# Low rows first, then each high row group against the weights' high and low half, in the expert pieces of a two-layer decoder

### Which function is being tuned?

```python
def swiglu(h, w_gate, w_up, w_down):
    return (jax.nn.silu(h @ w_gate) * (h @ w_up)) @ w_down

def moe_swiglu(h, router_w, w_gate, w_up, w_down):
    ...
    logits = jnp.dot(xf.astype(jnp.float32), router_w.astype(jnp.float32))
    top_logit, top_idx = lax.top_k(logits, TOP_K)
    gates = jax.nn.softmax(top_logit, axis=-1)
    ...                       # tokens sorted by expert into blocks of 128 rows
    yb = lax.map(expert_block, (buf.reshape(n_blocks, MOE_BLOCK, D), block_exp))
    y = yb.reshape(cap, D)[dest] * sorted_gate[:, None].astype(xf.dtype)
    out = jax.ops.segment_sum(y, sorted_tok, num_segments=n)
```

### What was edited?

In `expert_in` and `expert_down` the same 12 matmuls are issued in another order. Before: high rows with the high weights (4), low rows with the high weights (4), then the wait for `w_lo`, then high rows with the low weights (4). Now: low rows with the high weights (4), then the wait for `w_lo`, then for each group of high rows the matmul (in down pieces: the two matmuls) with the high weights and the one (the two) with the low weights. No instruction is added or dropped. The wait for `w_lo` stands before the fifth matmul of a piece and not before the ninth; those for `w_hi`, `ga_lo` and `eh_lo` stand at the piece's start as before, and `piece_used` is still given by the piece's last matmul. The other engines' programs are the same but for their line numbers.

```diff
@@ expert_in
                     for k in range(4):
-                        add(o, xe_hi[:, 4 * half + k, :], hi[:, k * CH:k * CH + CH], start=(half == 0 and k == 0))
-                    for k in range(4):
-                        add(o, xe_lo[:, 4 * half + k, :], hi[:, k * CH:k * CH + CH])
+                        add(o, xe_lo[:, 4 * half + k, :], hi[:, k * CH:k * CH + CH], start=(half == 0 and k == 0))
                     lo = low(n, b)
                     for k in range(4):
-                        last = add(o, xe_hi[:, 4 * half + k, :], lo[:, k * CH:k * CH + CH], stop=(half == 1 and k == 3))
+                        columns = slice(k * CH, k * CH + CH)
+                        add(o, xe_hi[:, 4 * half + k, :], hi[:, columns])
+                        last = add(o, xe_hi[:, 4 * half + k, :], lo[:, columns], stop=(half == 1 and k == 3))
                     last.then_inc(piece_used, 1)
@@ expert_down
                     for f in range(2):
                         for o in range(2):
-                            add(ps[:, 4 + o, :], he_hi[:, c % 2, 2 * half + f, :], hi[:, f * D + o * CH:f * D + o * CH + CH],
+                            add(ps[:, 4 + o, :], he_lo[:, c % 2, 2 * half + f, :], hi[:, f * D + o * CH:f * D + o * CH + CH],
                                 start=(c == 0 and half == 0 and f == 0))
-                    for f in range(2):
-                        for o in range(2):
-                            add(ps[:, 4 + o, :], he_lo[:, c % 2, 2 * half + f, :], hi[:, f * D + o * CH:f * D + o * CH + CH])
                     lo = low(n, b)
                     for f in range(2):
-                        for o in range(2):
-                            last = add(ps[:, 4 + o, :], he_hi[:, c % 2, 2 * half + f, :],
-                                       lo[:, f * D + o * CH:f * D + o * CH + CH], stop=(c == E_CH - 1 and half == 1 and f == 1))
+                        rows = he_hi[:, c % 2, 2 * half + f, :]
+                        for w in (hi, lo):
+                            for o in range(2):
+                                last = add(ps[:, 4 + o, :], rows, w[:, f * D + o * CH:f * D + o * CH + CH],
+                                           stop=(w is lo and c == E_CH - 1 and half == 1 and f == 1))
                     last.then_inc(piece_used, 1)
```

### What does the profiler show before the change?

One profiled execution on the slowest core, in us unless ns is written; L12 is line 12 of the kernel. 1 busy time (PEld: TensorE's weight loads), 2 busy tenths in 40 slices (PEclk: granted clock), 3 DMA queues, 4 the chain that ended last, 5 costly groups with the idle time before them and its releaser, 6 DMA issues.

```text
span 1402.6 us, 19224 instructions
## 1 busy us (share of the span) xinstructions
PE 1386.5 (99%) x7367; PEld 1181.9 (84%) x7367; DVE 1138.9 (81%) x861; ACT 935.4 (67%) x752; POOL 36.5 (3%) x52
## 2 busy tenths in 40 slices
PE   8999999999999999999999999999999999999997
PEld 7888999889888888888888888888888888888885
DVE  5866665546857999988888888898888889889897
ACT  5565444345555777777877777777777777777775
POOL 0010000000010020000000000000000000001200
PEclk9999999999999999999999999999999999999998
DMA  9734985555434999999999999999999999999993
GB/s 335 261 120 131 394 326 201 182 178 187 156 99 158 346 399 393 396 394 397 373 395 385 365 386 391 379 367 390 393 350 396 382 370 387 393 375 362 395 395 120
DMA packets 190910, 448.85 MB, mean 320 GB/s; under 512 B 8515, under 2 KB 11402, under 8 KB 190858
## 3 DMA queue, kind: packets, MB, share of 16 engines
q1 hardware_dynamic: 188890, 441.74, 85.8%
q0 software_dynamic: 1648, 5.78, 1.1%
q10 hardware_dynamic: 320, 0.60, 0.1%
HBM read 429.74 MB, written 18.36 MB: 319 GB/s over the span
## 4 chain that ended last, share of the span: by engine, by line
PE 98%; DVE 1%; ACT 0%; DMA 0%; issue 0%; DVEq 0%; ACTq 0%
PE ps L535 91%; PE ps L992 2%; PE ps L664 1%; PE ps L622 1%; PE ps L695 0%; PE ps L951 0%; PE ps L718 0%; PE ps L653 0%; DMA cst<-in_consts 0%; PE ps L540 0%; PE ps L683 0%; PE ps L962 0%; PE ps L678 0%; PE ps L684 0%; PE ps L665 0%; PE ps L606 0%
## 5 line engine op out<-in xcount | busy, mean ns | idle before, releaser
L385 DVE TENSOR_TENSOR w_lo<-raw,w_hi 128x2048 fp32r<-128x2048 f32 x401 | 915.0, 2291 | 184.6 <-ACT w_hi L380 183.6
L380 ACT ACTIVATE w_hi<-raw 128x2048 fp32r<-128x2048 f32 (+1 forms) x401 | 767.5, 1916 | 295.2 <-PE ps L535 292.5
L535 PE MATMUL ps<-w_hi,xe_hi 128*128 128x512 f32 x896 | 244.7, 395 | 0.0
L535 PE MATMUL ps<-w_hi,xe_lo 128*128 128x512 f32 x896 | 240.0, 390 | 0.0
L535 PE MATMUL ps<-w_lo,xe_hi 128*128 128x512 f32 x896 | 239.9, 389 | 0.0
L535 PEld LDWEIGHTS ps<-w_hi,xe_lo 128*128 128x128 f32 x896 | 168.2, 188 | 35.9
L535 PEld LDWEIGHTS ps<-w_lo,xe_hi 128*128 128x128 f32 x896 | 168.2, 188 | 35.5
L535 PEld LDWEIGHTS ps<-w_hi,xe_hi 128*128 128x128 f32 x896 | 164.6, 188 | 31.6
L535 PE MATMUL ps<-w_hi,he_hi 128*128 128x512 f32 x448 | 120.9, 391 | 0.0
L535 PE MATMUL ps<-w_lo,he_hi 128*128 128x512 f32 x448 | 120.3, 390 | 0.0
L535 PE MATMUL ps<-w_hi,he_lo 128*128 128x512 f32 x448 | 120.1, 389 | 0.0
(11 more groups left out here) (248 smaller groups left out, 961.5 us busy)
## 6 DMA issues: line engine op xcount, KB each, us to landing
raw<-in_expert_w_gate SPq DMA_DIRECT2D x112, 1024.0 KB, 7.6
raw<-in_expert_w_up SPq DMA_DIRECT2D x112, 1024.0 KB, 7.9
raw<-in_expert_w_down SPq DMA_DIRECT2D x112, 1024.0 KB, 7.7
raw<-in_w_in SPq DMA_DIRECT2D x24, 1024.0 KB, 6.5
raw<-in_dense_w_gate SPq DMA_DIRECT2D x11, 1024.0 KB, 6.9
raw<-in_dense_w_up SPq DMA_DIRECT2D x11, 1024.0 KB, 7.9
raw<-in_dense_w_down SPq DMA_DIRECT2D x11, 1024.0 KB, 5.0
raw<-in_w_out SPq DMA_DIRECT2D x8, 1024.0 KB, 5.3
```

Of the source, the lines that this page charges most:

```text
L380: nc.scalar.activation(half_of(w_hi, n, first), raw[:, n % RAW, first:PIECE], ACT.Copy).then_inc(hi_ready, 1)
L385: nc.vector.tensor_tensor(half_of(w_lo, n), raw[:, n % RAW, :], half_of(w_hi, n).bitcast(F32), ALU.subtract).then_inc(lo_ready, 1)
L535: return pe.matmul(o, stationary, moving, start=start, stop=stop, skip_group_check=True)
```

### What were the times without the change?

| | us |
|---|---|
| Median of 3 runs | 1404.3 (1404.04 to 1405.83) |
| Profiled execution, its own time | 1404.85 |
| Span of its trace | 1402.6 |
| TensorE busy in the span | 1386.5 (99%), 7367 matmuls |
| VectorE busy | 1138.9 (81%) |
| ScalarE busy | 935.4 (67%) |
| Expert part, 443.0 to 1390.6 in the span | 947.6 |
| Mean granted TensorE clock | 0.996 of full |

### What did the forecast say?

TensorE, busy 99% of the span and 98% of the last chain, was taken as the bound. The move counted 0 and four stalls 2.36 us, so 1404.3 + 2.36 = 1406.7 us; range 1404.0 to 1409.0.

### What happened to the run time?

The kernel needs nearly the same time, 0.19% more.

| | us |
|---|---|
| Median after, 20 runs | 1406.67 (1406.35 to 1408.55) |
| Median before, 20 runs beside it | 1404.12 (1403.84 to 1406.02) |
| Ratio | 1.0019, 95% interval 1.0013 to 1.0025 |
| Span of the profiled execution after | 1404.5 (before 1402.6) |

The change costs 2.55 us (1406.67 - 1404.12), 0.18%, and the interval of the ratio leaves out 1, so the cost is small but real. The forecast was 1406.7. Each kernel's runs fall in two groups about 1.8 us apart, and the median of 11 runs can fall in either. So the kernels are compared by lengths inside the expert part.

The account below looks back on a forecast made before the run.

Parts of the forecast that it names:

- The move itself costs nothing: In every piece, reordering the matmuls was put at 0: each costs 0.227 us in either place, a piece 2.72 us.
- the third: Rival: adjacent matmuls with the same rows run faster, at most 15 us gained, 1391.7 us; chance 0.07.
- the fourth rival: Switching between high and low weights costs, 1.6 us more at 1 ns each; chance 0.28 together with dearer handovers.
- Slack, not share: At each wait for `w_lo`, needed 0.91 us earlier, only pieces with slack under 1.07 us make TensorE late.
- The four places: Down pieces of chunks 2 and 5 (first block), 4 and 5 (last block): stalls of 0.57, 0.64, 0.58, 0.57 us.
- "hidden" rival: At the waits, slack has more room than thought; three or four stalls under 0.3, 1404.3 to 1405.3 us; chance 0.10.
- The price of a handover: At a late `w_lo`, the first matmul acts as if started 0.16 us after VectorE's end.
- The dearer 0.34: Rival: each late `w_lo` costs 0.34 us, not 0.16; sum 3.13, 1407.4 us; chance 0.28 together with costly alternation.
- The relief of the last place: Last block, chunk 5: VectorE, pushed back 0.24 us, gains 0.34, so slack is 0.48 and the stall 0.59 us.
- The sum: Four stalls in the first and last block add 0.57 + 0.64 + 0.58 + 0.57 = 2.36 us.
- A follower is covered by the stall ahead of it: The piece behind each stalled piece is under or near 1.07 us slack but adds nothing; a stall is paid once.

Follow-up runs that it names:

- e1: Kernel before with low rows first, then high rows with high weights, the wait for `w_lo` still ahead of the ninth matmul: 1404.28 us, ratio 0.9997.
- e2: Kernel before reordered: low rows, wait ahead of the fifth matmul, high rows with low weights, then with high weights, no alternation: 1406.58 us, ratio 1.0013.
- e3: Kernel before reordered: low rows first, the wait for `w_lo` ahead of the seventh matmul, two matmuls earlier than before: 1404.86 us, ratio 0.9997.
- f1: The change, but with the order of before (wait ahead of the ninth matmul) in the four down pieces that stalled: 1404.90 us, ratio 1.0005.
- f2: Kernel before, but with the changed order and wait ahead of the fifth matmul in the four down pieces that stalled: 1406.83 us, ratio 1.0016.
- f3: The change, with VectorE's small work (`block_list`, `block_columns`, `add_rows`) spread in parts ahead of gate and up pieces: 1404.57 us, ratio 1.0002.
- f4: The change's matmul order, with the wait only ahead of the first matmul reading `w_lo` (sixth in gate/up, seventh in down pieces): 1405.28 us, ratio 1.0006.
- e4: Kernel before with high-row pairs first, low rows last, wait ahead of the second matmul (third in down pieces): 1409.21 us, ratio 1.0030.

### Why was the prediction right, and where it was not?

- **The move itself costs nothing.** Held. Pieces are 2.72 us long with every order tried, the loop's blocks 118.51 in the change, e1, e2, e3, f1, f2, f3 and f4, and e1 stands at the time of before. Repeated rows gain nothing and alternating weights cost nothing: the third and the fourth rival fell, in a gate or up piece too, where before there were no pairs to read it from: 1116 more adjacent repeats changed no piece by more than 0.012 us outside the four places, and a matmul stays at 2.72/12 = 0.227 us. The Trainium skill, "TensorE: Matmul & The Clock Gate", section "Back-to-back issue gap", has 216 ns as the isolated gap of a 512-column matmul. The estimate that the 11 ns above it would go where rows repeat isn't borne out.
- **Slack, not share.** Held. The four places are those that the rows named, and no fifth stalled. The "hidden" rival fell: none of the four was under 0.5 us.
- **The price of a handover, 0.16 us.** Held. In the trace after, the second matmul starts 482.99 - (480.31 + 2.28) = 0.40 us behind the end of `w_lo`, against 0.39 from the earlier trace rows. The dearer 0.34 fell with it: e3 would have lost 1.5 us by that, and lost 0.8.
- **The relief of the last place.** Held, nearly: the stall there was 0.61 us where I had 0.59. I had VectorE pushed back by 0.24 us, waiting for ScalarE. It now shows 0.23. VectorE's timeline of after, for this and for the handover:

```profile
480.31 2.28 DVE L385 TENSOR_TENSOR w_lo<-raw,w_hi 128x2048 fp32r<-128x2048 f32 x1
...
1356.89 2.29 DVE L385 TENSOR_TENSOR w_lo<-raw,w_hi 128x2048 fp32r<-128x2048 f32 x1 [0.23 <-ACT w_hi L380]
```

- **The sum, short by 0.16 us.** 0.57 + 0.64 + 0.58 + 0.57 = 2.36 was predicted. The four pieces grew by 0.60, 0.66, 0.64 and 0.62, 2.52 in all, and the medians by 2.55. The stalls themselves, worked out as above, are 0.58, 0.64, 0.59 and 0.61, the last with the 0.02 that was there before, so 2.40 more than before. The other 0.12 is a term that the prediction doesn't have: behind a stall the next matmuls of the piece follow each other by up to 236 ns in the first block and 240 ns in the last, and not by 227. What slows them no run isolated.
- **A follower is covered by the stall ahead of it.** Held; f1 took the cover away and the followers stalled by 0.64 us together, 0.60 predicted then.
- **What the prediction didn't see.** It took the fifth matmul as the place of need. In the changed order the first matmul that reads `w_lo` is the sixth or the seventh; f4 shows that 1.7 of the 2.5 us come from waiting ahead of matmuls that don't need it.

### What carries over to other kernels?

TensorE was the whole path here, and the order of its equal matmuls was free, but the place of each wait was not: moved ahead by t, it cost t plus the handover less the slack, summed over the places where that is positive. So look for the smallest slack and not the usual one, in the first and the last pass above all, where other work stands in front of the producer. Put a wait directly ahead of the first instruction that reads the data. Small work moved out of the way of one consumer can hold up the next: list all consumers (here `w_lo`, `he_lo` and `hid`) and add up how long the producer takes to catch up.

### What did the runs show of the hardware?

A matmul whose weight load waits for VectorE behaved as if it started 0.16 us after VectorE's instruction ended: the second matmul came 0.39 to 0.40 us behind that end and 0.23 is its normal distance, whether TensorE had been idle for a while the earlier trace rows or the load was late under a running matmul, and in all four stalls after the change. Holes of up to 0.8 us in the matmul stream left the clock alone: in e4, with stalls of up to 1.1 us a piece, the granted clock reads 1.00 from 444 to 1396 us, and the pieces without a stall kept their lengths within 0.01 us.
